# Earlier weights of tokens, a held weight load, and tiles of x turned inside a product, in a two-layer decoder step

### Which function is being tuned?

```python
for l in range(DEPTH):                       # DEPTH = 2
    mp = mixer_ab(hp, ...) if l % 2 == 0 else mixer_cd(hp, ...)   # first: x @ w_in, gating, pooling
    hp = layer_norm(DN_ALPHA * hp + mp, ...)
    kp = mem_project(mem_prompt, w_k[l])     # (256 x 1024) @ (1024 x 1024)
    vp = mem_project(mem_prompt, w_v[l])
    hp = layer_norm(DN_ALPHA * hp + mem_attend(hp, kp, vp, w_q[l], w_o[l]), ...)
    # hier_moe: top group by logits, top two experts in it, weights from the softmaxes
    hid = silu(x @ w_gate[e]) * (x @ w_up[e]) * gate
    y  += hid @ w_down[e]                    # 1024 -> 512 -> 1024, 16 experts
    hp = layer_norm(DN_ALPHA * hp + y, ...)
# the same for hs (samples); kp, vp and the histories are outputs too
```

### Which lines change?

It has four parts. The first weight quarter is loaded ahead of the memory rows and split ahead of them, and TensorE starts when the identity is there. The five tiles of x are turned in the order 2, 3, samples, 0, 1: two before the last row tile of the value product, one in its middle and two after it. VectorE does the weights of tokens before the low halves of the second and third expert weights, no longer behind them. The seventh weight load of each expert stage (expert 1's first `w_up` half), and with it those behind it in the queue, waits until expert 0's rows are gathered.

```diff
+    X_AT = tuple(range(MT, TILES)) + tuple(range(MT))
...
@@ block.sync
-            sp.dma_start(mem_rows, a["mem_prompt"][0].rearrange("(m p) n -> p m n", p=P)).then_inc(sig("mem_landed"), 16)
...
+                    if key == ("wk0", 0):
+                        sp.dma_start(mem_rows, a["mem_prompt"][0].rearrange("(m p) n -> p m n", p=P)).then_inc(sig("mem_landed"), 16)
...
                         sp.wait_ge(sig("lo_made"), MOE_SPL[l] + k - MOE_RING + 1 + 12 * i)
+                        if k == MOE_RING:
+                            sp.wait_ge(sig("gathered0"), 16 * (l * EXPERTS // 2 + 1))
...
@@ block.tensor
-            pe.wait_ge(sig("consts"), 10)
+            pe.wait_ge(sig("consts"), 1)
+            keep_clock(IDLE_BANK, 10)
...
-            pe.wait_ge(sig("mem_hi"), past("mem_hi") + MT)
-            pe.wait_ge(sig("mem_lo"), past("mem_lo") + MT)
+            def x_columns(t):
+                tile = tile_at("x", t)
+                to_columns("x", t, rows(tile), h[:, tile, :], lambda: pe.wait_ge(sig("x_landed"), past("x_landed") + 32))
...
+                    if name == "wk0":
+                        pe.wait_ge(sig("mem_hi"), past("mem_hi") + m + 1)
+                        pe.wait_ge(sig("mem_lo"), past("mem_lo") + m + 1)
...
-                    row_product("kv", m, P, slice(m * P, m * P + P), n % 2, name, m == 0, m == MT - 1)
+                    last_rows = n == 2 * MT - 1
+                    row_product("kv", m, P, slice(m * P, m * P + P), n % 2, name, m == 0, m == MT - 1, (0, 1) if last_rows else None)
+                    if n == 2 * MT - 2:
+                        pe.wait_ge(sig("ws_copied"), past("ws_copied") + 1)
+                        pe.wait_ge(sig("hist_copied"), past("hist_copied") + 1)
+                        x_columns(0)
+                        x_columns(1)
+                    if last_rows:
+                        x_columns(2)
+                        row_product("kv", m, P, slice(m * P, m * P + P), n % 2, name, False, True, (2, 3))
...
-            for t in range(TILES):
-                to_columns("x", t, rows(t), h[:, t, :], lambda: pe.wait_ge(sig("x_landed"), 32))
+            x_columns(3)
+            x_columns(4)
...
@@ block.scalar
+            make_hi(("wk0", 0))
             for m in range(MT):
                 columns_hi("mem", m, P)
-            for q in range(4):
+            for q in range(1, 4):
                 make_hi(("wk0", q))
...
+                    if n == 2 * MT - 1:
+                        for t in range(3):
+                            columns_hi("x", t, rows(tile_at("x", t)))
...
-            for t in range(TILES):
-                columns_hi("x", t, rows(t))
+            for t in range(3, TILES):
+                columns_hi("x", t, rows(tile_at("x", t)))
...
@@ block.vector
+            make_lo(("wk0", 0))
             for m in range(MT):
                 columns_lo("mem", m, P)
-            for q in range(4):
+            for q in range(1, 4):
                 make_lo(("wk0", q))
...
+            for t in range(3):
+                if tile_at("x", t) == LASTT:
+                    dve.wait_ge(sig("x_hi"), past("x_hi") + t + 1)
+                    dve.tensor_copy(x_samples, pair_chunks(C_ + t % 2)[:, :, 0:NS])
+                columns_lo("x", t, rows(tile_at("x", t)))
             for u in range(2):
                 make_lo(("wz", u))
...
                 tokens(1, 0)
+                weights_and_slots(l)
                 for k in (1, 2):
                     make_lo_moe(l, k, 0)
-                weights_and_slots(l)
                 gathered_lo(0, 0)
```

More of the change, by code:

```diff
@@ L77, in trunk_kernel @@
     UV_AT = (LASTT,) + tuple(range(LASTT))
+    X_AT = tuple(range(MT, TILES)) + tuple(range(MT))
     def tile_at(tag, n):
-        return TILE_AT[n] if tag[:-1] in ("out", "o") else n
+        return TILE_AT[n] if tag[:-1] in ("out", "o") else X_AT[n] if tag == "x" else n
     def cols(t):
@@ L252, in trunk_kernel @@
     for event in ("tr", "hi", "lo"):
-        share("columns_" + event, [(f"{stage}_{event}", MT if stage in ("mem", "mem2") else 1 if stage == "xs" else TILES)
-                                   for stage in ("mem", "x", "xs", "out0", "o0", "mem2", "moe0", "out1", "o1")
-                                   if (stage != "mem2" or event != "lo") and (stage != "xs" or event == "lo")])
+        share("columns_" + event, [(f"{stage}_{event}", MT if stage in ("mem", "mem2") else TILES)
+                                   for stage in ("mem", "x", "out0", "o0", "mem2", "moe0", "out1", "o1")
+                                   if stage != "mem2" or event != "lo"])
     share("kv_mm", [("kv_mm", MT), ("kv2_mm", MT)])
@@ L267, in trunk_kernel @@
     share("early_a", [("mem_landed", 16), ("cache_a", EARLY_LANDED["a"])])
-    share("early_b", [("x_landed", 32), ("cache_b", EARLY_LANDED["b"])])
     share("tails_tr", [("tails_tr", 4), ("rows_summed", LASTT)])
@@ L865, in _ @@
                 for m in range(MT):
+                    if name == "wk0":
+                        pe.wait_ge(sig("mem_hi"), past("mem_hi") + m + 1)
+                        pe.wait_ge(sig("mem_lo"), past("mem_lo") + m + 1)
                     if n >= 2:
                         pe.wait_ge(sig("kv_copied"), n - 1)
-                    row_product("kv", m, P, slice(m * P, m * P + P), n % 2, name, m == 0, m == MT - 1)
+                    last_rows = n == 2 * MT - 1
[8 more added lines that the diff above has]
+                        row_product("kv", m, P, slice(m * P, m * P + P), n % 2, name, False, True, (2, 3))
                     n += 1
-            pe.wait_ge(sig("ws_copied"), past("ws_copied") + 1)
-            pe.wait_ge(sig("hist_copied"), past("hist_copied") + 1)
-            for t in range(TILES):
-                to_columns("x", t, rows(t), h[:, t, :], lambda: pe.wait_ge(sig("x_landed"), 32))
+            x_columns(3)
+            x_columns(4)
             pe.wait_ge(sig("x_hi"), past("x_hi") + TILES)
@@ L937, in _ @@
                 if t == 0:
-                    pe.wait_ge(sig("xs_lo"), past("xs_lo") + 1)
                     sample_product("uv", "wuv", 0)
@@ L1910, in _ @@
             dve.memset(zT[:, :, 0:HIST], 0.0).then_inc(sig("hist_zeroed"), 1)
+            for t in range(3):
[3 more added lines that the diff above has]
+                columns_lo("x", t, rows(tile_at("x", t)))
             for u in range(2):
                 make_lo(("wz", u))
-            for t in range(TILES):
-                columns_lo("x", t, rows(t))
-            dve.tensor_copy(x_samples, pair_chunks(C_ + LASTT % 2)[:, :, 0:NS]).then_inc(sig("xs_lo"), 1)
+            for t in range(3, TILES):
+                columns_lo("x", t, rows(tile_at("x", t)))
             for u in range(4):
```

### What does the profiler show before the change?

How to read it: one execution, slowest core, us unless ns; L and a number is a source line. 1 busy time by engine, 2 the same in 40 slices (tenths; PEclk the granted TensorE clock), 3 DMA queues, 4 the chain that set the end, 5 groups by cost and what they waited for, 6 DMA issues and landing times.

```text
span 1567.8 us, 22176 instructions
## 1 busy us (share of the span) xinstructions
PE 1451.5 (93%) x8615; PEld 1189.4 (76%) x8615; DVE 1087.3 (69%) x1329; ACT 707.6 (45%) x649; POOL 217.9 (14%) x328
## 2 busy tenths in 40 slices
PE   7899999899789999998999988998897999999985
PEld 5788789767578888885489956798676788888862
DVE  2625670456689999993979995703556799999945
ACT  3532131332367777772132123314304677777730
POOL 1101120002211111111400012200012121111113
PEclk9999999999999999999999999999999999999998
DMA  9520074153579999996773001651616699999964
GB/s 337 209 113 1 32 254 185 65 225 136 189 263 396 380 375 383 382 352 245 240 213 108 29 1 43 203 182 76 268 61 251 225 387 381 376 365 374 374 252 172
DMA packets 107140, 356.76 MB, mean 228 GB/s; under 512 B 12538, under 2 KB 42266, under 8 KB 90146
## 3 DMA queue, kind: packets, MB, share of 16 engines
q1 hardware_dynamic: 87952, 312.89, 53.8%
q0 software_dynamic: 15840, 40.03, 6.8%
q10 hardware_dynamic: 3265, 2.68, 0.6%
HBM read 343.33 MB, written 28.72 MB: 237 GB/s over the span
## 4 chain that ended last, share of the span: by engine, by line
PE 75%; DVE 14%; issue 4%; ACT 3%; DMA 2%; POOL 2%; SPq 0%; POOLq 0%; DVEq 0%; ACTq 0%
PE ps L1195 33%; PE ps L728 15%; PE ps L759 9%; PE ps L1338 4%; DVE wlo L1865 2%; PE ps L1181 2%; PE ps L1024 2%; PE ps L1046 2%; DVE arena L2417 2%; PE ps L999 2%; DVE gb L2417 2%; DVE xlo L1868 1%; PE ps L712 1%; DVE bn L1878 1%; DVE wlo L2101 1%
## 5 line engine op out<-in xcount | busy, mean ns | idle before, releaser
L2101 DVE TENSOR_TENSOR wlo<-raw,whi 128x2048 fp32r<-128x2048 f32 x128 | 289.9, 2285 | 25.4 <-ACT whi L1662 25.3
L1195 PE MATMUL ps<-whi,xhi 128*128 128x512 f32 x768 | 289.9, 405 | 13.9 <-issue 5.8
L1195 PE MATMUL ps<-wlo,xhi 128*128 128x512 f32 x768 | 283.2, 396 | 0.0
L1195 PE MATMUL ps<-whi,xlo 128*128 128x512 f32 x768 | 282.6, 395 | 0.0
L1662 ACT ACTIVATE whi<-raw 128x2048 fp32r<-128x2048 f32 x128 | 243.2, 1919 | 33.1 <-PE ps L1195 29.4
L1195 PEld LDWEIGHTS ps<-whi,xhi 128*128 128x128 f32 x768 | 143.1, 190 | 45.6 <-issue 8.7
L1195 PEld LDWEIGHTS ps<-wlo,xhi 128*128 128x128 f32 x768 | 145.1, 189 | 34.1
L1195 PEld LDWEIGHTS ps<-whi,xlo 128*128 128x128 f32 x768 | 145.9, 190 | 32.8
L2101 DVE TENSOR_TENSOR wlo<-arena,whi 128x2048 fp32r<-128x2048 f32 x64 | 146.3, 2287 | 19.0 <-ACT whi L1662 19.0
L1865 DVE TENSOR_TENSOR wlo<-raw,whi 128x2048 fp32r<-128x2048 f32 x48 | 108.7, 2286 | 64.0 <-ACT whi L1477 64.0
L1868 DVE TENSOR_TENSOR xlo<-ps,xhi 128x1024 fp32r<-128x1024 f32 (+2 forms) x108 | 107.1, 995 | 54.2 <-ACT xhi L1647 20.6
(11 more groups left out here) (346 smaller groups left out, 2148.1 us busy)
## 6 DMA issues: line engine op xcount, KB each, us to landing
raw<-in_w_up_dram SPq DMA_DIRECT2D x66, 1024.0 KB, 8.6
arena<-in_w_gate_dram SPq DMA_DIRECT2D x60, 1024.0 KB, 8.5
raw<-in_w_down_dram SPq DMA_DIRECT2D x60, 1024.0 KB, 7.8
raw<-in_w_k_dram SPq DMA_DIRECT2D x8, 1024.0 KB, 8.2
raw<-in_w_v_dram SPq DMA_DIRECT2D x8, 1024.0 KB, 11.4
raw<-in_w_q_dram SPq DMA_DIRECT2D x8, 1024.0 KB, 9.1
whi_rows<-in_cache_mem_k_dram SPq DMA_DIRECT2D x8, 1024.0 KB, 4.9
raw<-in_w_o_dram SPq DMA_DIRECT2D x8, 1024.0 KB, 6.8
```

The costliest lines, as they stand in the source:

```text
L1195: mm = pe.matmul(ps[:, bank + half, :], x[:, k, :], w[s][:, at:at + 512], start=(k == 0 and n == 0), stop=(k == 2 * k_unit - 1 and n == 2))
L2101: dve.tensor_tensor(wlo[s % RING][:, :], moe_raw[moe_slot(l, k)], whi[s % RING][:, :].bitcast(F32), ALU.subtract).then_inc(sig("lo_made"), 1)
```

### How long did it take before?

| | before |
|---|---|
| time, median of three runs | 1577.04 us |
| profiled execution: time, span | 1570.88 us, 1567.8 us |
| TensorE busy | 1451.5 us (93%) |
| VectorE busy | 1087.3 us (69%) |
| ScalarE busy | 707.6 us (45%) |
| chain that ended last: TensorE, VectorE, "issue" | 75%, 14%, 4% |
| granted clock, 70 to 80 us / 80 to 90 us | 0.83 / 1.00 |
| matmuls from 80 to 90 us, in z's product | 82 |
| TensorE's wait for gathered rows, two waits, longest | 8.8 us, 5.3 us |
| GpSimd's issue of a gather, median of 32 | 1.02 us |
| weights of tokens, layer 0 (six operations) | 417.26 to 418.37 us |

### What was predicted before the run?

TensorE was taken to set the time nearly everywhere, so gains come only where it idles: 0 + 1 + 1 + 4 + 2.5 = 8.5 us, giving 1568.5 us, range 1564.5 to 1573.5.

### Did it help?

New time over old: 0.9908, so faster.

The change makes the kernel faster: 1563.07 us (median of four runs, 1561.38 to 1565.12) against 1577.74 us (four runs, 1575.01 to 1580.22), a ratio of 0.9908 with a 95% interval of 0.9894 to 0.9922. That is 14.5 us by the ratio, 14.7 by the medians, where 8.5 were forecast.

A forecast was written before the change was run, and what follows sets the result against it.

The forecast's parts named there:

- The lead at the start: Start: first product some 2.5 us sooner than 14.93, but lost waiting for the values' weights, split after ScalarE's small loads; 0 us.
- Turning x inside the value product: Between value product and z: three turns (about 3.3 us) move into the product, about 4 us of chain remain; gain 1 us.
- 1 us more of clock in the product of z: Product of z: took 25.83 us, 23.4 at full clock; a shorter gap may return half of those 2.4 us, 1 us.
- its last sentence: Other side: gather's landing is its own latency, and longer idle before 41.53 lowers the value product's clock; 1579 us, slower 0.02.
- the gather was late by its long issue and by the loads in flight: Before expert 0: issue took 2.90 us under VectorE's low halves (median 1.02), rows arrived at 421.19 with loads in flight.
- The forecast rows at 417.5 us: Layer 0, expert 0: issue ends near 414.3, and with no loads beside it the rows land near 417.5.
- expert 0's, 4 us in layer 0 and about 2.5 in the other layer: Expert 0's gathered rows: earlier rows and a shorter turn gain 4 us in layer 0, about 2.5 of the other's 3.5 us wait.

The follow-up runs named there:

- both expert-stage parts: Kernel before plus weights of tokens ahead of the low halves and the seventh weight load held until expert 0's rows are gathered; 1564.37 us against 1576.7, 0.9911.

### Why the prediction had the direction right and the gain too small

The main cause: before expert 0 of each layer, the gather that fetches its token rows was slowed by VectorE's low halves of two expert weights, which ran beside its issue (2.90 us in place of 1.12) and released weight loads into its way (rows 5.0 us behind the issue's end in place of 3.3). TensorE waited 5.2 to 5.3 us for the rows in each layer, and its granted clock fell meanwhile from 1.00 to 0.50. Putting the weights of tokens (about 1.1 us of small operations) in front of the low halves, alone, gave a ratio of 0.9926 (1564.51 us against 1577.39), where the whole change gave 0.9908 (1563.07 against 1577.74).

- **The lead at the start was forecast to gain 0 us, and that was right.** The first product came 2.9 us sooner, but the weights of the next product, the values', are split only after ScalarE has issued its small loads. TensorE waited 2.8 us for these loads, and the value product began at 41.93 us against 41.53 before.

- **Turning x inside the value product was forecast to gain 1 us, and 1 us more of clock in the product of z; this step failed.** The gap between the value product and z did shrink, from 8.5 to 4.4 us, and 2.4 us of turns moved into the product, so the move itself was worth 1.7 us. But the lead at the start had become idle time, and the granted clock was 0.50 from 42 to 46 us: the value product's matmuls took 25.0 us in place of 22.4. The prediction named that idle stretch and its clock in its last sentence, but left them out of the sum; the 1579 us there were the author's estimate, and the start and x alone took 1573.98 us. The product of z took 25.84 us, unchanged, and began 1.3 us later: the shorter gap returned no clock (0.60 in z's first 3.3 us, 0.64 in the first 3.6 us before). The start and x alone, with the earlier weights of tokens and the held load taken out, still measured 0.9975 (0.9965 to 0.9985); of that 1.2 us lie outside the profiled span, and the rest wasn't found in the traces. In the joined change little of it is seen: 0.9911 without the start and x, 0.9908 with them.

- **That the gather was late by its long issue and by the loads in flight was the right mechanism.** The issue fell from 2.90 to 1.12 us, and the landing behind its end from 5.0 to 3.3 us in layer 0. The forecast rows at 417.5 us were for a gather issued at 413.23; from the issue's start to the turn that is 4.3 us, and it measured 4.39 in layer 0. That the landing could be the gather's own latency, as the last sentence of the prediction has it, isn't what the runs show: with the hold alone it was 3.25 us in place of 5.03. The step credited the landing to the held load, however. With the hold alone the kernel took 1571.72 us against 1576.7 (0.9960); with the weights of tokens alone the landing was 3.2 us as well, with the load leaving 1.9 us behind the issue's end by itself. On top of the new order, the hold shows no effect beyond the spread of the runs.

- **The terms that were mis-sized are expert 0's, 4 us in layer 0 and about 2.5 in the other layer.** They measured 6.0 and 6.2 us, taken from the gather's issue to the end of expert 0's first 48 matmuls, between a usual execution of the kernel before and the changed one. Of these, 3.5 and 3.8 us are the shorter way to the rows. The rest, 2.5 us per layer, is TensorE's clock: behind the wait the granted clock was 0.50 (1.00 in the changed kernel), so the turn and what follows it up to the product took 4.40 us in place of 3.65, and the 48 matmuls 13.1 us in place of 11.4. The prediction counted the turn alone and left the matmuls out. That the clock is a cost of its own, a run with none of the change shows: with 20 more idle products (their results are never read) behind the token search the rows came as late as before, and the kernel was 5.0 us faster (0.9968, 0.9955 to 0.9980), about 1.1 of them outside the span. The change doesn't secure this part in every execution: with the earlier weights of tokens and the held load alone, the granted clock of the profiled execution was 0.50 in layer 0 behind a wait of 1.75 us (418.5 to 425 us), and the 48 matmuls took 13.4 us.

- **One trace was taken for the kernel.** The profiled execution of before took 1570.88 us, when timed runs took 1575.0 to 1580.2. In it TensorE waited 3.5 us in layer 1, with a granted clock of 1.00 from 1207 to 1227 us, and layer 0's matmuls took 11.4 us. Against that trace the two stretches shrank by 4.3 and 3.6 us, so the forecast 4 and 2.5 came near for layer 0 and were low for layer 1. The kernel profiled again took 1576.81 us, with the two waits together 10.5 us in place of 8.8 and a granted clock of 0.50 behind them in both layers. The gap between 1570.88 and the timed runs stood in the numbers, and was a sign that the trace lacked some of the cost.

Between the two executions compared, 1576.81 and 1565.12 us, the time fell by 11.7 us: 12.3 in the two stretches ahead of and in expert 0, less 1.4 at the start and 0.5 behind layer 1's stretch, and 1.3 outside the span (time less span is 2.1 us for the changed kernel and 3.3 on average for the one before), whose origin is open. The other 3 us up to the medians' 14.7 are the spread of the runs: the changed kernel's profiled execution was 2.1 us above its median, and that of before 0.9 us below its own.

### What carries over to other kernels?

A short indirect DMA that TensorE waits for was better issued here beside small VectorE operations (1.12 us in place of 2.90), with subtractions of 2.28 us each behind it; look, too, at which load such long ones release, since moving them moved that load off the gather's rows as well (3.2 us from the issue's end to the rows in place of 5.0). Price an idle stretch of TensorE as its length plus what runs at a lower clock behind it (here waits of 5.2 to 5.3 us, and 2.5 us per layer behind them at a granted clock of 0.50), and read the lengths of the matmuls after the wait, not only the wait. When the profiled execution is quicker than all timed runs, profile the kernel once more before taking a term from it.

### What did the runs show of the hardware?

A gather's issue by GpSimd that began during one of VectorE's low halves ended 0.9 to 1.0 us behind the end of that operation. In the kernel before, profiled again, two low halves, 4.48 us together, started at 414.23 us, and the issue started at 414.60 and ended at 417.50, that is 0.99 us after the end of the first low half (416.51); the median of all 32 issues is 1.02 us. In the changed kernel the second gather's issue began during the second low half, and ended 0.9 us after it (422.14 against 421.25). The first gather's issue there began 0.74 us before the low halves, and took 1.12 us. From 400 us on, in the two profiled executions of the kernel before, in those of the changed kernel, the hold alone and the weights of tokens alone, the 16 gather issues that began during a low half took 2.44 to 2.97 us, and all others 0.94 to 1.12 us. An operation of GpSimd on a single value, which mostly took 0.18 us, behaved alike: begun inside the changed kernel's first low half, it ended with it, near 419.1 us.

```profile
417.17 1.92 POOL L2687 TENSOR_TENSOR wait_mark<-minus_half 1x1 f32<-1x1 f32 x1
```

What the issue waits for in a low half, the traces don't show.

Where one 1 MB weight load left within the gather's issue and the next 1.2 to 1.3 us behind its end, the gather's rows came 4.9 to 5.2 us behind the issue's end. Where the first load left 1.9 us or more behind the issue's end, it was 3.0 to 3.3 us: in the changed kernel, with both expert-stage parts, with the hold alone and with the weights of tokens alone.

With 20 more idle products the kernel was faster although they delayed the turn: in layer 0 TensorE was still busy with them when the rows had come, and the kernel was faster by 0.32%, about a fifth of it outside the span. The granted clock in layer 0 was 0.50 from 415 to 417.5 us, during the idle products, and 1.00 from 418 to 436 us, and expert 0's first 48 matmuls took 11.38 us in place of 13.11.
